# GpSimd adds pairs of squares ahead of the second norm's sums on TensorE

### What does this kernel compute?

```python
def rms_norm(x, g):
    xf = x.astype(jnp.float32)
    y = xf * lax.rsqrt(jnp.mean(xf * xf, axis=-1, keepdims=True) + EPS)   # mean over D_MODEL = 1024
    return (y * g.astype(jnp.float32)).astype(x.dtype)

def layer(x, l, cond, ...):
    ...                                   # pooling, attention, gating -> y_a, y_b, y_c
    y = jnp.concatenate([y_a, y_b, y_c], axis=-1) @ w_out[l]
    x = x + g1 * y
    h2 = rms_norm(x, norm2_g[l]) * (1.0 + sc2) + sh2
    gate, up = jnp.split(h2 @ w_ffn_in[l], 2, axis=-1)
    x = x + g2 * ((jax.nn.silu(gate) * up) @ w_ffn_out[l])
    return x, k_cat, v
```

### What was edited?

GpSimd adds the squares of blocks `m - 1` and `m` (odd `m`) of the second norm into the buffer of the odd one, and the matmul by ones takes that sum; for even `m` the matmul is left out. The matmuls of odd `m` keep their places. ScalarE's reuse of an even block's buffer waits for GpSimd's add where it waited for the matmul. GpSimd's program has the 8 adds of tiles 0 and 1 ahead of the first `gate` piece of a layer, and one add of tile 2 ahead of each of the first two `gate` and `up` pieces.

```diff
+    pool_sq = count("pool_sq")
@@ pe_program, stat(tag, m, t)
-            e.wait_ge(*act_sq.at((tag, t, m)))
-            ins = e.matmul(PS[:, stat_bank(tag, t), :], ONES[:], SQB[state["sq"] % 4], start=(m == 0), stop=(m == 7))
+            pairs = tag[0] == "n2"
+            if pairs and m % 2 == 0:
+                state["sq"] += 1
+                return
+            if pairs:
+                e.wait_ge(*pool_sq.at((tag, t, m)))
+            else:
+                e.wait_ge(*act_sq.at((tag, t, m)))
+            ins = e.matmul(PS[:, stat_bank(tag, t), :], ONES[:], SQB[state["sq"] % 4], start=(m == pairs), stop=(m == 7))
@@ act_program, square_read(user)
+            if tag[0] == "n2" and m % 2 == 0:
+                return pool_sq.at((tag, t, m + 1))
@@ pool_program
+        def pair_sum(l, m, t):
+
+            n = SQ_BEFORE[l] - 24 + 8 * t + m
+            tag = ("n2", l)
+            e.wait_ge(*act_sq.at((tag, t, m)))
+            e.tensor_tensor(out=SQB[n % 4], in0=SQB[(n - 1) % 4], in1=SQB[n % 4], op=ALU.add).then_inc(*pool_sq.up((tag, t, m)))
+
         in_slot = [None] * RING_SLOTS
         for key, src, nk in pieces:
+            if key[0] in ("gate", "up") and key[2] < 2:
+                n = 2 * key[2] + (key[0] == "up")
+                if n == 0:
+                    for t in range(2):
+                        for m in (1, 3, 5, 7):
+                            pair_sum(key[1], m, t)
+                pair_sum(key[1], 2 * n + 1, 2)
```

### What did one profiled run look like?

One profiled execution on the slowest core, in us unless ns is written; L12 is line 12 of the kernel. 1 busy time (PEld: TensorE's weight loads), 2 busy tenths in 40 slices (PEclk: granted clock), 3 DMA queues, 4 the chain that ended last, 5 costly groups with the idle time before them and its releaser, 6 DMA issues.

```text
span 1317.3 us, 22173 instructions; the slowest of 8 cores (1312.6 to 1317.3 us)
## 1 busy us (share of the span) xinstructions
PE 1211.8 (92%) x7370; PEld 604.6 (46%) x7370; DVE 548.5 (42%) x983; ACT 547.1 (42%) x790; POOL 129.1 (10%) x199
## 2 busy tenths in 40 slices
PE   2669989999999999999998998999999999999995
PEld 1334445654444444444444444655444444444443
DVE  1156857656411121113254784765631111121346
ACT  2464689965511111111165558996651111111112
POOL 2000420000010000000010152000000000000000
PEclk9789999999999999999998998999999999999998
DMA  9934233541265443223322423353214232323215
GB/s 178 228 85 89 57 65 66 85 77 23 43 99 94 80 76 53 49 44 57 60 43 55 97 50 65 66 98 65 38 27 82 47 65 35 62 44 60 45 29 192
DMA packets 32841, 94.60 MB, mean 72 GB/s; under 512 B 5472, under 2 KB 8928, under 8 KB 31968
## 3 DMA queue, kind: packets, MB, share of 16 engines
q0 software_dynamic: 24336, 75.41, 34.6%
q1 hardware_dynamic: 8400, 17.78, 3.8%
HBM read 158.09 MB, written 10.49 MB: 128 GB/s over the span
## 4 chain that ended last, share of the span: by engine, by line
PE 77%; ACT 7%; DMA 6%; DVE 5%; issue 4%; DVEq 0%; ACTq 0%; SPq 0%; POOL 0%; POOLq 0%
PE PS L808 28%; PE PS L835 10%; PE PS L791 6%; PE PS L768 6%; PE PS L526 5%; PE PS L638 5%; ACT ARENA L1034 4%; PE PS L845 4%; DMA RING<-w_in 3%; PE PS L622 3%; PE PS L542 2%; DMA RING<-w_ada 2%; PE PS L858 2%; PE PS L876 1%; DMA EDGE<-c_edge 1%
## 5 line engine op out<-in xcount | busy, mean ns | idle before, releaser
L808 PE MATMUL PS<-HY,RING 128*128 128x512 bf16 x1728 | 374.6, 379 | 1.2 <-DVE ARENA L1457 1.2
L808 PEld LDWEIGHTS PS<-HY,RING 128*128 128x128 bf16 x1728 | 168.7, 98 | 204.3 <-issue 2.5
L1457 DVE TENSOR_TENSOR ARENA<-PS,XB 128x512 bf16<-128x512 f32 x132 | 84.5, 685 | 329.2 <-PE PS L808 271.5
L1044 ACT ACTIVATE XB<-PS 128x512 bf16<-128x512 f32 x132 | 70.8, 598 | 356.3 <-PE PS L808 315.8
L1034 ACT ACTIVATE ARENA<-PS,NBA 128x1024 bf16<-128x1024 f32 x176 | 186.5, 1115 | 15.7 <-PE PS L623 15.1
L912 ACT ACTIVATE SQ<-X 128x512 bf16<-128x512 f32 (+1 forms) x116 | 70.2, 620 | 222.8 <-DVE X L1450 174.1
L526 PE MATMUL PS<-HY,RING 128*128 128x512 bf16 x576 | 134.3, 382 | 5.6 <-ACT ARENA L1108 2.1
L1450 DVE SCALAR_TENSOR_TENSOR X<-PS,MOD,X 128x512 f32<-128x512 f32 x90 | 67.5, 750 | 169.9 <-PE PS L845 128.3
L835 PE MATMUL PS<-ARENA,RING 128*128 128x512 bf16 x576 | 126.3, 379 | 1.9 <-DVE ARENA L1457 1.4
L638 PE MATMUL PS<-ARENA 128*128 128x129 bf16 x1408 | 110.1, 224 | 0.3 <-ACT ARENA L1034 0.3
L638 PEld LDWEIGHTS PS<-ARENA 128*128 128x128 bf16 x1408 | 82.3, 99 | 36.2 <-issue 33.8
(11 more groups left out here) (163 smaller groups left out, 1184.3 us busy)
## 6 DMA issues: line engine op xcount, KB each, us to landing
RING<-w_ffn_in POOLq DMA_DIRECT2D x44, 512.0 KB, 6.1
RING<-w_ada POOLq DMA_DIRECT2D x36, 512.0 KB, 7.2
RING<-w_in POOLq DMA_DIRECT2D x18, 512.0 KB, 7.0
RING<-w_ffn_out POOLq DMA_DIRECT2D x16, 512.0 KB, 5.7
X<-xin SPq DMA_DIRECT2D x6, 1024.0 KB, 12.4
RING<-w_out POOLq DMA_DIRECT2D x8, 512.0 KB, 7.7
yout<-X SPq DMA_DIRECT2D x4, 1024.0 KB, 4.5
ARENA<-w_ada POOLq DMA_DIRECT2D x6, 512.0 KB, 26.3
```

Source lines behind the costliest of these rows:

```text
L808: ins = e.matmul(PS[:, base + t, :], slot[:, k, jj * 128:jj * 128 + 128], HY[:, k, tile(t)], start=(k == 0), stop=(k == 7))
L1044: e.activation(out=XB[:, b, :], in_=PS[:, psum.bank(key), :], func=AF.Silu).then_inc(*psum.empty(key))
L1457: e.tensor_tensor(out=ACTB[:, j, tile(t)], in0=PS[:, psum.bank(key), :], in1=XB[:, len(ffn_done) % 3, :], op=ALU.mult).then_inc(*psum.empt ...
```

### How long did it take before?

| | |
|---|---|
| time, median of 3 runs | 1318.68 us |
| the profiled execution's own time | 1318.83 us |
| its span on the slowest core | 1317.3 us (1312.6 to 1317.3) |
| TensorE matmul busy | 1211.8 us (92%) |
| VectorE, ScalarE busy | 548.5 us, 547.1 us (42% each) |
| GpSimd busy | 129.1 us (10%), 199 instructions |
| chain that ended last | TensorE 77%, ScalarE 7%, DMA 6%, VectorE 5% |
| transfers of `w_ffn_in` into the ring | 512 KB each, 6.1 us from issue to landing |
| granted TensorE clock, mean of the cores | 0.977 to 0.984 |

### Did it help?

Run time went up by 1.0%.

The changed kernel takes 1332.7 us in the median of 4 runs (1331.93 to 1333.56) against 1318.49 us (four runs) before: ratio 1.0104, 95% interval 1.0092 to 1.0116, so 14.2 us slower. The predicted 1332 us is 0.7 us off.

What follows compares the result with a forecast made beforehand. TensorE was taken as the limit. From 1318.49 us, 24 pairs at +0.59 us add 14 us, less 1 us for the first pairs, plus 0 to 1 us for late weight transfers: 1332 us, range 1323 to 1339.

Steps and rivals of the forecast that it cites:

- the add: GpSimd's sum of two squares, between an odd block's square and its matmul: 1.27 us in the median, bf16 as f32.
- A wait of 0.81 us for a regular pair: At an odd block's sum matmul, TensorE waits 0.81 us for GpSimd and has saved 0.22: +0.59 us a pair.
- the two handoffs: Before and after GpSimd's add: 0.16 us on each side, as between VectorE and ScalarE.
- The first pairs cost less; I take off 1 us: First pairs of a layer, where a transpose gives TensorE other work: they cost less, 1 us taken off.
- The 5.2 us saved on TensorE: Second norm's sums: leaving out 12 matmuls of squares in each of two layers removes 5.2 us from TensorE's chain.
- The weight transfers, 0 to 1 us: Transfers behind GpSimd's adds start about 2.5 us later, arriving about when the delayed TensorE wants them: 0 to 1 us.
- the squares' buffers: Buffers holding the second norm's squares: claimed to come free in time.

### Why the prediction came out right, and which of its steps did not

The prediction: with half of the second norm's sum matmuls gone, TensorE reaches the sum of an odd block 0.78 us after its square, the detour over GpSimd takes 1.27 us and two handoffs of 0.16 us, so that each of 24 pairs costs 0.59 us net; less 1 us for the first pairs, plus 0 to 1 us for late weight transfers: 1332 us. Measured were 1332.7 us, and 1318.49 us before. That the total is only 0.7 us off is in part luck: two terms were wrong in opposite directions.

**The main cause of the slowdown is TensorE's wait for GpSimd's add in front of each pair's sum.** With the adds still done but read by nobody, the kernel took 1317.0 us; with the sums moved one projection group later, so that the add has 1.73 us more, 1314.4 us; the kernel before took 1319.75 us beside both. Neither kernel took any work from GpSimd.

**A wait of 0.81 us for a regular pair: the right mechanism, too large by 0.16 us.** One turn of two projection groups of eight matmuls takes 4.32 us in the changed kernel; without any wait it would be 16 projection matmuls and one of the sum, 17 x 0.216 = 3.67 us, so the wait is 0.65 us. The mis-sized terms are the add, 1.15 us where 1.27 us was assumed from the existing adds of f32 inputs, and the two handoffs, 0.14 us each and not 0.16. Where VectorE at the same time scales a finished tile for the norm, the turn is 4.45 us, as the add then takes 1.29 us. Against the 3.88 us before, a regular pair costs 0.44 to 0.57 us, 0.49 us in the mean, and not 0.59.

**"The first pairs cost less; I take off 1 us": the step that failed, as it left out the clock.** It made up for the one above. On core 7 the first two pairs of layer 0 together cost 2.1 us; the sum had 1.2 us for two pairs, less 0.5 us taken off, 0.7 us. The reason given, a transpose that gives TensorE other work, holds for the second pair: four transposes (0.44 us) stand ahead of its sum, and TensorE does not wait there. What was not reckoned with stands at the first pair. The chain there on core 7 (start us, us, what; pieces under 0.14 us left out, and one of 0.24 us ahead of the first):

```profile
291.21 0.75 DVE X L1460
292.10 0.64 ACT SQ L922
292.88 1.16 POOL SQ L1663
294.04 0.14 issue
294.17 0.59 PE PS L483
294.76 3.90 PE PS L776 x12
```

VectorE is still finishing the last attention block, so the second residual starts only at 291.21. Before, TensorE waited 1.35 us for the first block's square; now it runs on to the first pair's sum and stands there for 2.40 us. Then its clock falls. The busy time by stretch, core 7 (stretch and its length; busy us and instructions of TensorE, its weight loads, VectorE, ScalarE and GpSimd; granted clock, DMA share, GB/s):

```profile
291.70:294.20 2.50, 0.10 (x2) 0.06 (x2) 0.91 (x2) 1.26 (x2) 1.15 (x1) 0.93 0.00 0
294.20:297.20 3.00, 3.00 (x8) 1.08 (x9) 0.63 (x1) 0.00 (x0) 0.00 (x0) 0.50 0.00 0
297.20:300.00 2.80, 2.80 (x16) 1.51 (x15) 1.36 (x3) 0.69 (x2) 1.16 (x1) 0.99 0.01 3
```

After a stretch with TensorE nearly idle the granted clock is 0.50, the 1.2 GHz level; behind it it is back at the 2.4 GHz level. From the sum at 294.17 to the matmul at 297.11 seven starts took 2.94 us where 7 x 0.216 = 1.51 us would do. That is 1.4 us lost, in 13 of the 16 cases (8 cores, 2 layers): the output projection takes 54.5 to 54.9 us there. In the other three the clock stays at 1.00 behind the same stall and the projection takes 53.4 us; the first two pairs then cost 0.8 us, close to the 0.7 us of the prediction. With the matmuls of the even blocks put back the stall is split in two and the clock stays at 1.00 in all 16 cases (core 7, the two waits and the stretch behind the first):

```profile
290.27 0.38 PE L480 MATMUL PS<-SQ,ONES 128*128 128x512 bf16 x1 [1.35 <-ACT SQ L926]
293.06 0.38 PE L480 MATMUL PS<-SQ,ONES 128*128 128x512 bf16 x1 [0.68 <-POOL SQ L1668]
290.30:293.30 3.00, 2.32 (x11) 0.91 (x12) 1.29 (x2) 1.26 (x2) 1.15 (x1) 1.00 0.00 0
```

The Trainium skill (TensorE: Matmul & The Clock Gate, Part 1) describes such a gate: idleness throttles the array to half rate and sustained work releases it. The trace agrees, with 0.50 and 1.00 as the levels.

**The 5.2 us saved on TensorE: right as a matmul count, but not kept.** The prediction netted 0.22 us saved against 0.81 us waited in each pair. With the 24 matmuls put back the kernel took 1331.1 us, not the 1338 us that a saving of its own would make: the left-out matmul stood between the end of the group and the sum that waits, and its 0.22 us only became waiting (TensorE idle for 0.49 us without it, 0.27 us with it). The net was reckoned rightly; as a saving it exists only once the wait is gone.

**The weight transfers, 0 to 1 us, and the squares' buffers: right.** The last of the four transfers starts 3.06 us behind the first feed-forward matmul in place of 0.70, lands 8.0 to 9.3 us behind it, and is wanted at 9.5: TensorE never waited for them in the changed kernel, as it was itself late. With the waits for GpSimd gone they cost about 1 us a layer (0.7 to 1.1 in the mean of the cores). ScalarE waited for VectorE's residual alone in the projection of layer 0 on core 7, never for a buffer.

Put together, for both layers: 20 regular pairs at 0.49 us (on core 7, 43.74 us from the second pair's sum to the last against 38.86 before) are 9.8 us, the first two pairs of each layer 1.7 us, and the clock 1.4 us in 13 of 16 cases, 2.3 us a run: 13.8 us, as the four stages show. The prediction had 20 x 0.59 = 11.8 us for the regular pairs, 4 x 0.59 - 1 = 1.4 us for the first ones, and nothing for the clock: errors of -2.0, +0.3 and +2.3 us, which mostly cancel.

### What carries over to other kernels?

Taking work from a busy engine by sending data over another engine needs room between producer and consumer in the first engine's own order; measure that room (here 0.78 us) against the detour's whole length with its handoffs (1.43 us) before counting what is saved. If it falls short, the consumer has to move later with it: here one group later (1.73 us) took back all of the 14 us. A transfer that is issued behind the new work inherits its delay, and shows it only when the larger wait is gone.

### What did the runs show of the hardware?

- GpSimd's add of two 128x512 blocks takes 1.156 us in the median with bf16 inputs and 1.266 us with f32 inputs, the output bf16 in both: inputs of half the width save only 9%.
- A stall of 2.4 us on TensorE was followed by half the granted clock in 13 of 16 cases, at a cost of 1.3 to 1.5 us each; the stall of 1.35 us at the same place in the kernel before was so in none of 16.
- VectorE and GpSimd hold each other up where both read two operands from SBUF: in the changed kernel the 64 adds that overlap such a VectorE product take 1.28 to 1.30 us, the other 128 take 1.14 to 1.16. Timeline of core 7:

```profile
314.75 1.28 DVE L1225 TENSOR_TENSOR TMPF<-X,RSTD 128x512 f32<-128x512 f32 x2
...
315.76 1.29 POOL L1663 TENSOR_TENSOR SQ<-SQ 128x512 bf16<-128x512 bf16 x1 [3.16 <-ACT SQ L922]
315.95 0.75 DVE L1460 SCALAR_TENSOR_TENSOR X<-PS,MOD,X 128x512 f32<-128x512 f32 x1
316.62 1.58 DVE L1225 TENSOR_TENSOR TMPF<-X,RSTD 128x512 f32<-128x512 f32 x2
```

The add starts while a VectorE product is running and takes 1.29 us in place of 1.15; the next pair of products starts under the add and takes 1.58 us in place of 1.28, while the residual, which reads one operand from PSUM, keeps its 0.75 us. The Trainium skill (SBUF — State Buffer, Who interferes with whom) has this as an exclusive lock of the shared port pair, with `tensor_tensor` of two SBUF inputs as a case. The trace agrees that both are held up, the add by 0.14 us and the pair of products by 0.30 us; all of the 0.30 falls on the product that starts under the add (0.98 us in place of 0.68).
